# Two transformer blocks in one kernel: half-sized first loads, fill matmuls placed ahead of the data, and one weight difference a step later

**Profile.** How to read it: one execution, slowest core, us unless ns; L and a number is a source line. 1 busy time by engine, 2 the same in 40 slices (tenths; PEclk the granted TensorE clock), 3 DMA queues, 4 the chain that set the end, 5 groups by cost and what they waited for, 6 DMA issues and landing times.

```text
span 2477.6 us, 30328 instructions
## 1 busy us (share of the span) xinstructions
PE 2468.1 (100%) x11944; PEld 2069.8 (84%) x11944; DVE 1845.4 (74%) x1465; ACT 1244.0 (50%) x1115; POOL 41.1 (2%) x56
## 2 busy tenths in 40 slices
PE   9999999999999999999999999999999999999999
PEld 9988888888888888888888888888888888888887
DVE  5556555899999999987676656557888888888765
ACT  5445444655555555556544443345555555555453
POOL 0000000000000000000000000000000000000000
PEclk9999999999999999999999999999999999999999
DMA  8555455565555555554655555556555555655643
GB/s 273 186 161 164 164 195 184 196 223 200 188 189 197 192 203 201 189 211 153 220 183 190 169 194 183 204 186 222 200 193 200 198 193 202 203 203 199 212 159 114
DMA packets 238108, 476.72 MB, mean 192 GB/s; under 512 B 9974, under 2 KB 10550, under 8 KB 237254
## 3 DMA queue, kind: packets, MB, share of 16 engines
q1 hardware_dynamic: 234390, 460.25, 54.9%
q0 software_dynamic: 3600, 15.25, 1.8%
q10 hardware_dynamic: 32, 0.01, 0.0%
HBM read 471.28 MB, written 4.19 MB: 192 GB/s over the span
## 4 chain that ended last, share of the span: by engine, by line
PE 99%; DVE 0%; issue 0%; ACT 0%; DMA 0%; DVEq 0%; ACTq 0%
PE acc L1954 53%; PE acc L2195 7%; PE acc L2197 7%; PE acc L2196 7%; PE acc L1947 6%; PE aux L2195 5%; PE aux L2197 5%; PE aux L2196 5%; PE aux L1996 1%; PE aux L2264 1%; PE aux L2388 0%; PE acc L2003 0%; PE aux L2064 0%; PE aux L2045 0%; PE aux L2145 0%
## 5 line engine op out<-in xcount | busy, mean ns | idle before, releaser
L1954 PE MATMUL acc<-w_hi,act_hi 128*128 128x512 f32 x1932 | 758.1, 392 | 0.8 <-DVE w_lo L1140 0.8
L1954 PE MATMUL acc<-w_hi,act_lo 128*128 128x512 f32 x1932 | 752.4, 389 | 0.0
L1954 PE MATMUL acc<-w_lo,act_hi 128*128 128x512 f32 x1932 | 751.9, 389 | 0.0
L1134 DVE TENSOR_TENSOR w_lo<-raw,w_hi 128x2048 fp32r<-128x2048 f32 (+1 forms) x192 | 429.0, 2236 | 289.6 <-ACT w_hi L720 289.6
L720 ACT ACTIVATE w_hi<-raw 128x2048 fp32r<-128x2048 f32 (+1 forms) x192 | 359.2, 1871 | 547.0 <-PE acc L1954 468.5
L736 ACT ACTIVATE w_hi<-mem 128x2048 fp32r<-128x2048 f32 x168 | 322.0, 1917 | 255.5 <-PE aux L2197 146.8
L1954 PEld LDWEIGHTS acc<-w_hi,act_hi 128*128 128x128 f32 x1932 | 362.7, 188 | 77.0 <-issue 2.3
L1954 PEld LDWEIGHTS acc<-w_hi,act_lo 128*128 128x128 f32 x1932 | 362.6, 188 | 76.1
L1954 PEld LDWEIGHTS acc<-w_lo,act_hi 128*128 128x128 f32 x1932 | 362.9, 188 | 73.6
L1140 DVE TENSOR_TENSOR w_lo<-mem,w_hi 128x2048 fp32r<-128x2048 f32 x168 | 384.3, 2288 | 53.8 <-ACT w_hi L736 53.6
L730 ACT ACTIVATE w_hi<-raw 128x2048 fp32r<-128x2048 f32 x140 | 268.4, 1918 | 304.3 <-PE acc L1954 164.5
(11 more groups left out here) (192 smaller groups left out, 2120.9 us busy)
## 6 DMA issues: line engine op xcount, KB each, us to landing
raw<-in_w_in SPq DMA_DIRECT2D x104, 1024.0 KB, 5.2
raw<-in_w_ffn_up SPq DMA_DIRECT2D x48, 1024.0 KB, 5.1
mem<-in_w_ffn_down SPq DMA_DIRECT2D x44, 1024.0 KB, 5.2
mem<-in_w_down SPq DMA_DIRECT2D x44, 1024.0 KB, 5.1
mem<-in_w_ffn_up SPq DMA_DIRECT2D x40, 1024.0 KB, 5.0
raw<-in_w_ple_gate SPq DMA_DIRECT2D x32, 1024.0 KB, 5.4
raw<-in_w_gate SPq DMA_DIRECT2D x24, 1024.0 KB, 5.2
raw<-in_w_up SPq DMA_DIRECT2D x24, 1024.0 KB, 5.3
```

What stands on the lines that cost most here:

```text
L1134: v.tensor_tensor(w_lo[:, u % SPL, 0:c], raw[:, r % RAW, 0:c], w_hi[:, u % SPL, 0:c], ALU.subtract).then_inc(lo_done, 1)
L1954: mm = pe.matmul(acc[:, s, m, 0:width], x[:, k, c], w, start=start and n == 0, stop=stop and n == 2, skip_group_check=True)
```

**Old kernel.**

| what | value |
|---|---|
| time before, median of 3 | 2479.93 us (2479.49 to 2480.95) |
| the profiled execution's own time | 2479.78 us |
| its span | 2477.6 us |
| TensorE busy | 2468.1 us (100%) |
| VectorE busy | 1845.4 us (74%) |
| ScalarE busy | 1244.0 us (50%) |
| DMA over the span | 476.72 MB, mean 192 GB/s |
| granted TensorE clock | 0.999 |

**Task.**

```python
xf = x.astype(jnp.float32)
y = xf * lax.rsqrt(jnp.mean(xf * xf, axis=-1, keepdims=True) + EPS)
h = (y * w.astype(jnp.float32)).astype(x.dtype)
proj = h @ w_in[i]
...
x = x + (jax.nn.silu(h2 @ w_gate[i]) * (h2 @ w_up[i])) @ w_down[i]
```

**Patch.** The first quarter of x and the first weight unit come in two halves each, in the order x, weight, x, weight; the other three quarters and units stay whole. TensorE's fill matmuls are 4 ahead of the wait for the identity, 3 ahead of the first turn, 9 between its halves and 3 behind it (before: 13, 12 and 5). The second turn moves from ahead of the first unit to behind the first of its four tiles. ScalarE does a small copy before any data is there, so that its table is loaded then. The splits of the first turn and the first unit are interleaved by halves on ScalarE and VectorE, and the second unit's split is now in halves (the first unit's was before). In the first round of the second feed-forward network, `form3` is made after another unit's remainder and not before it. The identity's own load is the same as before.

```diff
+            half = units[0][0].nk // 2
+            sp.dma_start(x_sb[:, :, 0:N // 2], x_dram[:, :, 0:N // 2]).then_inc(first_x, 16)
+            sp.dma_start(raw_slot(0, KU, N)[:, 0:half, :], units[0][0].src[:, 0:half, :]).then_inc(first_in, 16)
+            sp.dma_start(x_sb[:, :, N // 2:N], x_dram[:, :, N // 2:N]).then_inc(x_in[0], 16)
+            sp.dma_start(raw_slot(0, KU, N)[:, half:KU, :], units[0][0].src[:, half:KU, :]).then_inc(raw_in[0], 16)
-            for n in range(NG):
+            for n in range(1, NG):
                 sp.dma_start(xc(n), x_dram[:, :, N * n:N * n + N]).then_inc(x_in[n], 16)
                 load_units(n, n + 1)
...
+            def first_split():
+                act.wait_ge(cols_done, 1)
+                act.wait_ge(first_turned, 1)
+                first_tiles(0)
+                act.wait_ge(first_in, 16)
+                act.activation(w_hi[:, 0, 0:HALF], raw[:, 0, 0:HALF], ACT.Copy).then_inc(first_hi, 1)
+                act.wait_ge(turn_full, 1)
+                first_tiles(2)
+                act.wait_ge(raw_in[0], 16)
+                act.activation(w_hi[:, 0, HALF:], raw[:, 0, HALF:], ACT.Copy).then_inc(hi_done, 1)
...
+            act.wait_ge(ones_done, 1)
+            act.activation(stat[:, 255:256], half_neg[:, 0:1], ACT.Copy)
+            first_split()
...
+            def first_rest():
+                d = turns[0]
+                for part in range(2):
+                    v.wait_ge(*((tile_hi, 1), (turn_hi, 1))[part])
+                    for k in (2 * part, 2 * part + 1):
+                        s = turned if k == 3 else vec_step
+                        v.scalar_tensor_tensor(act_lo[0][:, k, :], fours(aux01)[:, k, :], d.col[:, k:k + 1],
+                                               act_hi[0][:, k, :].bitcast(F32), ALU.mult, ALU.subtract).then_inc(s, 1)
+                        did(s)
+                    at = slice(HALF * part, HALF * part + HALF)
+                    v.wait_ge(*((first_hi, 1), (hi_done, 1))[part])
+                    own.order()
+                    v.tensor_tensor(w_lo[:, 0, at], raw[:, 0, at], w_hi[:, 0, at],
+                                    ALU.subtract).then_inc((first_lo, lo_done)[part], 1)
...
-                    if j == 0:
+                    if j == (1 if isinstance(i, int) and i == 0 else 0):
                         form3(1, i)
...
                 for k in range(d.nk):
+                    if u == 0 and k == 1:
+                        turn(1)
                     if u == 0 and k == d.nk // 2:
-                        pe.wait_ge(lo_done, 1)
+                        pe.wait_ge(turned, 1)
+                    if u <= 1 and k == d.nk // 2:
+                        pe.wait_ge(lo_done, u + 1)
...
+            def first_turn():
+                d = turns[0]
+                free("01", (turned, 1), (turn_hi, 1))
+                for k in range(d.tiles):
+                    if k % 2 == 0:
+                        pe.wait_ge((first_x, x_in[0])[k // 2], 16)
+                    for m in range(M):
+                        mm = pe.transpose(aux01[:, T * k + P * m:T * k + P * m + P], d.src[:, m, P * k:P * k + P], ident[:])
+                    if k == 1:
+                        mm.then_inc(first_turned, 1)
+                        warm(9)
+                mm.then_inc(turn_full, 1)
...
+            pe.wait_ge(ones_done, 1)
+            warm(4)
             pe.wait_ge(const_in, 16)
             pe.wait_ge(mix_in, 16)
             pe.transpose(aux[:, 2, 0:DK], vec_rows[0:DK, :], ident[0:DK, 0:DK]).then_inc(cols_full, 1)
-            pe.wait_ge(ones_done, 1)
-            warm(13)
-            turn(0)
-            warm(12)
-            turn(1)
-            warm(5)
+            warm(3)
+            first_turn()
+            warm(3)
```

More of the change, by code:

```diff
@@ L242, in build_two_blocks @@
         turn_full, tile_hi, turn_hi, turned = sem("turn_full"), sem("tile_hi"), sem("turn_hi"), sem("turned")
-        first_hi, first_lo = sem("first_hi"), sem("first_lo")
+        first_x, first_in, first_turned, first_hi, first_lo = (
+            sem("first_x"), sem("first_in"), sem("first_turned"), sem("first_hi"), sem("first_lo"))
         squared = sem("squared")
@@ L715, in split @@
                 c = columns(u)
-                if u == 0:
-                    act.activation(w_hi[:, 0, 0:HALF], raw[:, 0, 0:HALF], ACT.Copy).then_inc(first_hi, 1)
-                    act.activation(w_hi[:, 0, HALF:], raw[:, 0, HALF:], ACT.Copy).then_inc(hi_done, 1)
+                if u == 1:
+                    act.activation(w_hi[:, 1, 0:HALF], raw[:, 1, 0:HALF], ACT.Copy).then_inc(first_hi, 1)
+                    act.activation(w_hi[:, 1, HALF:], raw[:, 1, HALF:], ACT.Copy).then_inc(hi_done, 1)
                     return
@@ L771, in turn, with first_tiles @@
                          turn_hi if k == 3 else tile_hi if k == 1 else act_step, scale=d.col[:, k:k + 1])
+            def first_tiles(k0):
+                d = turns[0]
+                for k in (k0, k0 + 1):
+                    step(ACT.Copy, act_hi[0][:, k, :], fours(aux01)[:, k, :],
+                         turn_hi if k == 3 else tile_hi if k == 1 else act_step, scale=d.col[:, k:k + 1])
+            def first_split():
[8 more added lines that the diff above has]
+                act.activation(w_hi[:, 0, HALF:], raw[:, 0, HALF:], ACT.Copy).then_inc(hi_done, 1)
             def square_pair(src, sums, junk=sq_junk):
@@ L780, in square_first @@
                 act.wait_ge(x_in[n], 16)
+                if n == 0:
+                    act.wait_ge(first_x, 16)
                 square_pair(xc(n), ssq1[:, n, :])
@@ L1108, in _ @@
             act.dma_start(vec_rows[0:DK, :], a[VEC_ROWS[0]][0].rearrange("(r c) -> r c", c=P)).then_inc(mix_in, 16)
-            walk(lambda u: split(u + SPL) if u >= -SPL else None, tasks, -SPL - 1, F1)
+            act.wait_ge(ones_done, 1)
+            act.activation(stat[:, 255:256], half_neg[:, 0:1], ACT.Copy)
+            first_split()
+            walk(lambda u: split(u + SPL) if u > -SPL else None, tasks, -SPL, F1)
             ffn1()
@@ L1123, in remainder @@
                     return
-                if u == 0:
-                    v.wait_ge(first_hi, 1)
-                    v.tensor_tensor(w_lo[:, 0, 0:HALF], raw[:, 0, 0:HALF], w_hi[:, 0, 0:HALF],
+                if u == 1:
+                    v.wait_ge(first_hi, 2)
+                    v.tensor_tensor(w_lo[:, 1, 0:HALF], raw[:, 1, 0:HALF], w_hi[:, 1, 0:HALF],
                                     ALU.subtract).then_inc(first_lo, 1)
-                    v.wait_ge(hi_done, 1)
-                    v.tensor_tensor(w_lo[:, 0, HALF:], raw[:, 0, HALF:], w_hi[:, 0, HALF:],
+                    v.wait_ge(hi_done, 2)
+                    v.tensor_tensor(w_lo[:, 1, HALF:], raw[:, 1, HALF:], w_hi[:, 1, HALF:],
                                     ALU.subtract).then_inc(lo_done, 1)
@@ L1915, in _ @@
             did(cols_done)
-            walk(lambda u: remainder(u + SPL) if u >= -SPL else None, tasks, -SPL - 1, F1, first)
+            first_rest()
+            walk(lambda u: remainder(u + SPL) if u > -SPL else None, tasks, -SPL, F1, first)
             ffn1()
@@ L1959, in multiply @@
                 d, needs = units[u]
-                for s, n in needs:
+                for s, n in needs if u else ():
                     pe.wait_ge(s, n)
@@ L1963, in multiply @@
                     pe.wait_ge(acc_free, d.group - 1)
-                if u:
+                if u > 1:
                     pe.wait_ge(lo_done, u + 1)
                 else:
-                    pe.wait_ge(first_lo, 1)
+                    pe.wait_ge(first_lo, u + 1)
                 if u == UNITS - 1:
```

**After the run.** Run time stayed within half a per cent, down by 0.16%.

| what | before | after |
|---|---|---|
| time, median | 2480.28 us (20 runs, 2479.36 to 2481.01) | 2476.27 us (20 runs, 2475.95 to 2477.18) |
| the profiled execution's own time | 2479.78 us | 2476.13 us |
| its span | 2477.6 us | 2474.0 us |
| first product of the first unit | 13.10 us | 8.99 us |
| transposes of the third quarter of x | 18.94 us | 15.72 us |

The ratio after to before is 0.9984, with a 95% interval of [0.9978, 0.9991]: the kernel became faster by 4.0 us, or 0.16%.

A forecast was written before the change was run, and what follows sets the result against it. TensorE was taken as the limit over nearly the whole span. From 2479.93, 1.7 us for the earlier start and 0.8 us for the later weight difference gave 2477.4 us, range 2475.8 to 2479.3.

The forecast's parts named there:

- main term: Start of the kernel: first product 2 to 3 us earlier, said 1.7 us after the second turn's share is taken off.
- Only the first 19 us and one weight difference can give anything: Whole span: TensorE is the limit nearly throughout; its named waits are only 2.8, 0.8 and 0.2 us.
- The chain at the start is led by the loads: Start: first product at 13.10 stands behind x turned at 7.64, weight split at 10.15, difference at 11.26, second-quarter transposes at 11.19.
- x can be turned near 6, the weight split near 7.5 to 8, the products start near 10: Start with half loads: 1.07 us split and 1.23 us difference follow; fills then push products to about 11, 2 to 3 us earlier.
- the nine fills between the half turns push that to about 11: Start, TensorE: 18 fill instructions at the slow early rate, 4.81 us for 26, take 3.3 us.
- the early fill may shorten them: Start: TensorE's fill from about 1.1 us may shorten the fills between the half turns; no size given.
- The second turn inside the first unit takes back 1.0 us: First unit: the second turn's 1.04 us now falls inside it; about 1.0 taken off leaves 1.0 to 2.1, say 1.7 us.
- The shift is kept by the later units: Units after the first: same order, and their chain moves with the turn, so the earlier start is expected to be kept.
- The later weight difference gives 0.8 us: Later step of the weight difference: a needed remainder goes first on VectorE, gaining 0.8 us.
- The table load and the identity give nothing more by themselves: Table load and identity: no further gain claimed from either by itself.
- an idle gap keeps TensorE slow into the first unit, for some 4 us: Between early fill and first turn: 48 products take some 4 us more, ending about 2481.5 us; slower given 0.02.

**Why the prediction was right in its direction and range, and too small in its main term.**

The forecast was 2477.4 us, a gain of 2.5 us that was reckoned from a time before of 2479.93. Measured were 2476.27 against 2480.28, a gain of 4.0 us (0.16%, within 0.2% as forecast). The range held in part by luck: it was wide enough for a start that was misread, as the steps below show.

**The main cause of the measured outcome.** Most of the gain comes at the start, and it takes two parts together: the fill matmuls (matmuls that compute nothing and only keep TensorE busy) had to be cut and moved, and the first loads had to be halved. The first product starts at 8.99 us instead of 13.10, and after the second turn (the transposes of the second quarter of x), which moved behind it, 3.22 us of the 3.6 us between the two spans are left. Four kernels show the interplay. The kernel before with the new fills alone took 2478.82 us (1.6 us less than the before beside it). The changed kernel with the old fills took 2479.49 us (0.5 us less, which is not clear of the noise). With both, the gain is 4.0 us, so 1.9 us of it come only from the combination. Putting whole loads back into the changed kernel cost 2.2 us (2478.49), and taking all its fills away cost 1.9 us (2478.18).

The reason is that TensorE's stream is in order. Before, it ran from 2.99 to 13.10 without a wait for data: 60 fill instructions and two turns filled the time. Data that came sooner would have found the engine busy, and with the old fills and half loads it did: first product at 12.96. With fewer fills the loads come to the front. In the changed kernel with whole loads, the split of the first weight unit waited for its load until 9.12 us, and its difference was done at 11.44, just ahead of the first product at 11.49. With the half loads the split started at 6.62, 2.50 us sooner, and the first product came at 8.99, 2.50 us sooner as well.

The pace of TensorE is a second matter. With fewer fills and whole loads the first quarter of x came at 6.0 to 6.1 us, TensorE idled for 1.05 to 1.18 us, and 18 fill instructions then took 3.2 to 3.5 us instead of 2.17. That the gap was the cause is not shown: without the four early fills there was no gap from 3.05 on, and the same 18 took 4.02 us. The changed kernel's own start is not the same each time either. In one execution the fast pace was there by 5 us and the first product came at 8.99; in one of the kernel that differs only in the later weight difference it was there from about 7 us, and the first product came at 9.21.

What remains open: the half loads were only run together with the splits by halves, the early table load and the second turn's move. With whole loads, all the rest of the change together brought 1.95 us and the new fills alone 1.62, so those three bring little by themselves (the later weight difference is in the 1.95 too); no run has the half loads without them.

The steps of the prediction, one by one:

- *Only the first 19 us and one weight difference can give anything.* Right: 3.22 and 0.46 us add up to the spans' difference.
- *The chain at the start is led by the loads: the first quarter of x lands and is transposed at 7.64, the weight unit lands before its split at 10.15.* This step was misread. The wait table names no DMA behind the identity in the kernel before, and the split waited for ScalarE's own tiles, which waited 4.07 us for TensorE. With the new fills alone, the whole quarter of x was turned at 6.14 instead of 7.64, and in the changed kernel with whole loads the weight unit could be split at 9.12. The loads were hidden behind the fills.
- *x can be turned near 6, the weight split near 7.5 to 8, the products start near 10, and the nine fills between the half turns push that to about 11.* This is the term that was mis-sized: the first product came 4.11 us sooner, where 2 to 3 were forecast. Measured: x at 4.75, split at 6.62, products at 8.99. The half load of the weight was put about 1 us too late, and it set the start. The fills, which were to push the start back by 1 us, pushed it by nothing in this execution and by 0.2 us in the other trace of the same start. They were costed at 4.81 us for 26, which gives 3.3 us for 18, but those 26 ran partly at the slow pace and partly at the fast one; 18 took 2.17 and 2.74 us in these two traces, and 4.02 at the slow pace. That the early fill may shorten them was in the forecast, but it was not worked out. A smaller slip: 2 to 3 us less 1.0 is 1.0 to 2.0, and not 2.1.
- *The second turn inside the first unit takes back 1.0 us.* Right: from its first product to the transposes behind it the first unit takes 6.73 us (8.99 to 15.72) instead of 5.84 (13.10 to 18.94), 0.89 more. 4.11 less 0.89 is the 3.22 that is left, where the forecast had 1.7.
- *The shift is kept by the later units.* Right: 3.22 us at the third quarter of x and again at the fourth.
- *The later weight difference gives 0.8 us.* Half right: the wait of 0.79 us went, and a new one of 0.33 us came for a later remainder of the same round. With that step alone put back, the kernel took 2476.56 us, 0.29 us more.
- *The table load and the identity give nothing more by themselves.* The traces agree, though no run has the table load alone. It lasted 1.28 us. In the kernel before, it ran at 3.35, and ScalarE's first tile came only at 8.71. With the new fills alone it ran from 3.68 to 4.96, so left in its place it would have ended ahead of the changed kernel's first tile at 5.46 too.
- *On the other side: an idle gap keeps TensorE slow into the first unit, for some 4 us.* It did not occur here. In the changed kernel TensorE is busy for 6.27 of the 6.31 us from 1.09 to 7.40. With no fills at all TensorE stands idle for 1.58 and 1.87 us ahead of the two half turns and is slow into the first unit (the second turn takes 1.91 us instead of 1.03), and the kernel takes 1.9 us more, half of what was said.

The medians differ by 4.01 us and the profiled pair by 3.65. The profiled execution of before lies 0.50 us under its median, that of after 0.14 under its own.

**What to carry to other kernels.**

Fill matmuls are work in an in-order stream, so before loads are made smaller or earlier, look whether the engine waits for them at all: a start without a single wait for data can be bound by its own fill. Size the fills so that each group ends when the next data lands, and cost them at both paces, as the moment at which the pace rises differs from one execution to the next. When a wait is removed by moving work in a stream, look for the wait that the moved work makes for the next consumer: the gain is the difference of the two.

**What the runs showed of the hardware.**

TensorE's pace early in the kernel changes by about a factor of two while the granted clock in the profile reads 1.00 in every stretch. The view of windows shows it (stretch, busy time with the number of matmuls in brackets, granted clock, DMA share, GB/s). The kernel before:

```profile
6.00:6.50 0.50, 0.50 (x4) 1.00 0.93 311
6.50:7.00 0.50, 0.50 (x7) 1.00 0.98 344
```

The changed kernel:

```profile
4.00:4.50 0.50, 0.50 (x4) 1.00 0.98 219
4.50:5.00 0.50, 0.50 (x6) 1.00 0.80 229
5.00:5.50 0.50, 0.50 (x7) 1.00 0.90 326
```

The kernel with the later weight difference put back, which has the same start as the changed kernel:

```profile
6.50:7.00 0.50, 0.50 (x5) 1.00 0.96 295
7.00:7.50 0.50, 0.50 (x7) 1.00 1.01 391
```

The changed kernel with the first loads whole, where the engine had stood idle for 1.05 us up to 6.02:

```profile
5.50:6.00 0.50, 0.00 (x0) 1.00 0.74 270
...
8.50:9.00 0.50, 0.50 (x4) 1.00 1.04 406
9.00:10.00 1.00, 1.00 (x8) 1.00 1.05 406
10.00:11.00 1.00, 1.00 (x11) 1.00 1.06 397
```

By the granted clock all of these are the upper level, 2.4 GHz; the counts of 4 and 7 in half a microsecond say that the first stretches ran at about half of that. The pace rose at about 6.5 us where the fills began at 2.99, at about 4.7 where they began at 1.09 and at about 7 in another execution of the same start, and between 9 and 10 where the engine had been busy, then idle for 1.05 us, and busy again from 6.02. Without the four early fills it rose only at about 9 us too, though the engine had been busy without a gap from 3.05. The Trainium skill, in "TensorE: Matmul & The Clock Gate", section "What's actually happening", says that the lower clock is the default and that activity releases the higher one; the traces agree in the pace, with 4 starts in half a microsecond and then 7. The same page, in the section "Seeing it yourself", warns that the clock events of a profile can be unreliable on this chip, which fits a column of 1.00 beside a halved pace.

The moment of the rise is not the same in every execution. The same four transposes, started at 4.75 us in two executions of the same start, took 0.60 and 1.06 us. The same 26 fill instructions, started at 2.99 and 3.04 us, took 4.81 us in the kernel before and 5.49 us in the changed kernel with the old fills. That this is also what spreads the times of the kernel before over 1.7 us (2479.36 to 2481.01) is an inference, as one execution of each kernel has a trace. The Trainium skill's section named first says that the monitor does not start with the kernel and that the point of the rise is run-variable; the 0.46 us between the two runs of the transposes and the 0.68 us between those of the fills agree.

The load of the table took 1.28 us in both kernels. The Trainium skill, in "ScalarE: Activation LUTs", section "What ACT_TABLE_LOAD costs", gives 1283 ns for the load itself and 2.66 us together with a drain of the engine; the traces agree with the first figure, and no separate row shows the second.

Halving the first load of x, from 512 KB to 256 KB, brought its arrival forward by 1.4 to 1.6 us: the whole quarter was waited for until 6.02 and 6.14, the half until 4.65 without any fills, and without the four early fills the half was turned at 4.49 with no wait, all with other loads in flight. Halving the first load of the weight, from 1 MB to 512 KB, let its split start at 6.62 instead of 9.12, again with the wait named in both traces.
